# An encoder layer in one kernel: probability copies split between two engines, operand splits moved into earlier pauses, the last output tile in halves

### Which function is being tuned?

```python
def _layer(x, pos, lw, cache):
    h = _rmsnorm(x, lw['g_pre_mix'])
    q_mla, ckv, kpe, q_swa, k_swa, v_swa, gates = _mixer_inputs(
        h, pos, lw['w_in'], lw['g_q'], lw['w_uq'], lw['g_kv'])
    ...
    branches = jnp.stack([o_mla, o_swa], axis=2)       # softmax attention: latent, and sliding window
    proj = jnp.einsum('btnc,ncd->btnd', branches, lw['w_branch'])
    mixed = jnp.sum(gates * proj, axis=2) @ lw['w_out']
    x = x + _rmsnorm(mixed, lw['g_post_mix'])
    h2 = _rmsnorm(x, lw['g_pre_ffn'])
    gu = h2 @ lw['w_gate_up']                          # 1024 x 5632
    f = (jax.nn.silu(gu[..., :D_FF]) * gu[..., D_FF:]) @ lw['w_down']
    x = x + _rmsnorm(f, lw['g_post_ffn'])
    return x, (ckv, kpe, buf_k, buf_v)
```

### What was edited?

Five edits. The copies of transposed probabilities are shared out: units 768 or 1024 wide are copied half by ScalarE and half by VectorE, units of `("mla_p", 0)` by VectorE alone, all others by ScalarE as before. The splits of FFN operands 0 and 1 move from after the output projection's last tile to ahead of (ScalarE) and inside (VectorE) its first tile, operand 2's split and a difference move ahead of the last tile's parts, and ScalarE does a Sqrt on a constant before the first tile. Twelve identity transposes follow the first `h_turn`. The last output tile is finished and stored in two halves, by two DMA queues. A scratch tile becomes bfloat16 and moves.

```diff
+def turned_by(u):
+    kind, a, _ = UNITS[u]
+    if kind == "mla_p" and a >= 2:
+        return "both"
+    return "dve" if (kind, a) == ("mla_p", 0) else "act"
...
-    junk_m = area("junk_m", [P, D], 30720)
+    junk_m = area("junk_m", [P, D], 32768, BF16)
...
             def pt_copy(u):                                   # ScalarE
                 w = unit_width(u)
+                if turned_by(u) == "dve":
+                    return
                 act.wait_ge(pt_full, u + 1)
                 if u >= 2:
                     act.wait_ge(pv_done, u - 1)
-                if w > 2 * P:
-                    act.activation(probs_T[:, u % 2, 0:2 * w].rearrange("p (c n) -> p c n", c=2), ps[:, 4:6, 0:w],
-                                   ACT.Copy).then_inc(pt_rdy, 1)
+                if turned_by(u) == "both":
+                    to, src = (probs_T[:, u % 2, 0:w], ps[:, 4, 0:w])
                 else:
...
+                act.activation(to, src, ACT.Copy).then_inc(pt_act, 1)
...
             for t in range(TILES):
                 wo_square(0, t)
 
+            act.activation(sd_h[:, 7:8], eps_c[:, 0:1], ACT.Sqrt)
             act.wait_ge(w_used, WO0 + 4)
             split_hi(0, 16 * (GU0 // 4 + 1))
             split_hi(1, 16 * (GU0 // 4 + 1))
+            op_split_hi(0)
+            op_split_hi(1)
...
-            op_split_hi(0)
-            op_split_hi(1)
+            op_split_hi(2)
             h2_hi_copies(TILES - 1)
-            op_split_hi(2)
             act.activation(ssq_h[:, 7:8], eps_c[:, 0:1], ACT.Silu)
...
+            act.wait_ge(y_rdy, TILES + 1)
+            act.dma_start(y_rows(TILES - 1)[:, 512:1024], f_t[:, TILES - 1, 512:1024]).then_inc(y_st, 16)
...
             h_turn(0)                                         # TensorE
+            for n in range(12):
+                pe.transpose(ps[:, 4, 0:P], ident[:], ident[:])
...
+            def pt_copy(u):                                   # VectorE
+                w = unit_width(u)
+                if turned_by(u) == "act":
+                    return
+                dve.wait_ge(pt_full, u + 1)
+                if u >= 2:
+                    dve.wait_ge(pv_done, u - 1)
+                if turned_by(u) == "both":
+                    to, src = (probs_T[:, u % 2, w:2 * w], ps[:, 5, 0:w])
+                else:
+                    to, src = (probs_T[:, u % 2, 0:2 * w], ps[:, turn_banks(u)[0], 0:2 * w])
+                dve.tensor_copy(to, src).then_inc(pt_dve, 1)
...
                 if 1 <= i < NU + 1:
                     normalise(i - 1)
+                if 2 <= i < NU + 2:
+                    pt_copy(i - 2)
...
                 if t:
                     h2_lo_parts(t - 1)
+                else:
+                    op_split_lo(0)
+                    op_split_lo(1)
...
-            op_split_lo(0)
-            op_split_lo(1)
             difference("m5", 1)
+            difference("m6", 1)
+            op_split_lo(2)
             h2_lo_parts(TILES - 1)
             dve.wait_ge(w_used, WO0 + 8)
             dve.tensor_tensor(sums(0), rows_at(1, 0), rows_at(1, 1), ALU.add).then_inc(sc_sum, 1)
-            op_split_lo(2)
-            difference("m6", 1)
...
-                dve.scalar_tensor_tensor(out=f_t[:, t, :], in0=f_t[:, t, :], scalar=r_z[:, 0, c], in1=x1_r[:, t, :],
-                                         op0=ALU.mult, op1=ALU.add).then_inc(y_rdy, 1)
+                for cols in ((slice(0, D),) if t < TILES - 1 else (slice(0, 512), slice(512, D))):
+                    dve.scalar_tensor_tensor(out=f_t[:, t, cols], in0=f_t[:, t, cols], scalar=r_z[:, 0, c],
+                                             in1=x1_r[:, t, cols], op0=ALU.mult, op1=ALU.add).then_inc(y_rdy, 1)
```

More of the change, by code:

```diff
@@ L183, in turned_before, with turned_count @@
     return max((v for v in range(u) if set(turn_banks(v)) & set(turn_banks(u))), default=None)
+def turned_by(u):
[3 more added lines that the diff above has]
+    return "dve" if (kind, a) == ("mla_p", 0) else "act"
+def turned_count(u, who):
+    return sum(turned_by(v) in (who, "both") for v in range(u + 1))
 def probs_place(u):
@@ L459, in build_layer @@
             sem(n) for n in ("probs_rdy", "s_full", "s_nm", "s_exp", "s_inv", "s_norm"))
-        pt_full, pt_rdy, pv_done, o_hi, o_lo = (
-            sem(n) for n in ("pt_full", "pt_rdy", "pv_done", "o_hi", "o_lo"))
+        pt_full, pt_act, pt_dve, pv_done, o_hi, o_lo = (
+            sem(n) for n in ("pt_full", "pt_act", "pt_dve", "pv_done", "o_hi", "o_lo"))
         c_full, c_nm, c_exp, c_inv, c_norm = (sem(n) for n in ("c_full", "c_nm", "c_exp", "c_inv", "c_norm"))
@@ L561, in job_copies, with pt_copied @@
             return [(v_p[:, n, :], bank[:, :])]
+        def pt_copied(eng, u):
+            if turned_by(u) != "dve":
+                eng.wait_ge(pt_act, turned_count(u, "act"))
+            if turned_by(u) != "act":
+                eng.wait_ge(pt_dve, turned_count(u, "dve"))
         def o_copies(k, hi):
@@ L692, in _ @@
                 load(u % 4, wdn_v[:, 2 * k:2 * k + 2, half * 512:(half + 1) * 512], 512)
-            for t in range(TILES):
+            for t in range(TILES - 1):
                 sp.wait_ge(y_rdy, t + 1)
                 sp.dma_start(y_rows(t), f_t[:, t, :]).then_inc(y_st, 16)
-            sp.wait_ge(y_st, 16 * TILES)
+            sp.wait_ge(y_rdy, TILES)
+            sp.dma_start(y_rows(TILES - 1)[:, 0:512], f_t[:, TILES - 1, 0:512]).then_inc(y_st, 16)
+            sp.wait_ge(y_st, 16 * (TILES + 1))
         @block.gpsimd
@@ L882, in pt_copy @@
                     act.wait_ge(pv_done, u - 1)
-                if w > 2 * P:
-                    act.activation(probs_T[:, u % 2, 0:2 * w].rearrange("p (c n) -> p c n", c=2), ps[:, 4:6, 0:w],
-                                   ACT.Copy).then_inc(pt_rdy, 1)
-                else:
-                    act.activation(probs_T[:, u % 2, 0:2 * w], ps[:, turn_banks(u)[0], 0:2 * w], ACT.Copy).then_inc(pt_rdy, 1)
+                if turned_by(u) == "both":
+                    to, src = (probs_T[:, u % 2, 0:w], ps[:, 4, 0:w])
+                else:
+                    to, src = (probs_T[:, u % 2, 0:2 * w], ps[:, turn_banks(u)[0], 0:2 * w])
+                act.activation(to, src, ACT.Copy).then_inc(pt_act, 1)
             def o_evac(u):
@@ L1001, in _, with op_split_hi @@
                 split_hi(j, 16 * ((WO0 + 4 + j) // 4 + 1), wo_hi[:, j, :])
+            def op_split_hi(m):
+                kind, p = PRODUCTS[m]
+                if kind in DIFFERENCES:
+                    act.wait_ge(op_diff, difference_count(kind, p))
+                else:
+                    s = pair_slots(p)[kind == "m3"]
+                    act.wait_ge(w_raw[s % 4], 16 * (s // 4 + 1))
+                if p > 1:
+                    act.wait_ge(op_used, product_count(kind, p - 1))
+                act.activation(op_parts(kind, p)[0][:], op_source(kind, p), ACT.Copy).then_inc(op_hi_rdy, 1)
             def wo_square(half, t):
@@ L1044, in _ @@
                                bias=eps_c[:, 0:1]).then_inc(h2_sd, 1)
[L1045 to L1054, removed]
             def read_product(n):
@@ L1339, in turn @@
                 if turned_before(u) is not None:
-                    pe.wait_ge(pt_rdy, turned_before(u) + 1)
+                    pt_copied(pe, turned_before(u))
                 for c in range(2):
@@ L1353, in outputs @@
                 pt = probs_T[:, u % 2, 0:2 * w].rearrange("p (c n) -> p c n", c=2)
-                pe.wait_ge(pt_rdy, u + 1)
+                pt_copied(pe, u)
                 before = last_in_bank(g)
@@ L1716, in normalise @@
                 dve.tensor_tensor(to, to, inv_c[:, cols].unsqueeze(2).to_broadcast([P, 2, nk]), ALU.mult).then_inc(s_norm, 1)
+            def pt_copy(u):
[8 more added lines that the diff above has]
+                else:
+                    to, src = (probs_T[:, u % 2, 0:2 * w], ps[:, turn_banks(u)[0], 0:2 * w])
+                dve.tensor_copy(to, src).then_inc(pt_dve, 1)
             def o_evac(u):
@@ L1848, in _, with op_split_lo @@
             dve.wait_ge(wo_in, 16 * (TILES + 2))
+            def op_split_lo(m):
+                kind, p = PRODUCTS[m]
+                dve.wait_ge(op_hi_rdy, m + 1)
+                hi, lo = op_parts(kind, p)
+                dve.tensor_tensor(lo[:], op_source(kind, p), hi[:].bitcast(F32), ALU.subtract).then_inc(op_lo_rdy, 1)
             def wo_gain(half, t):
@@ L1887, in _ @@
                                          op0=ALU.mult, op1=ALU.mult).then_inc(h2_norm, 1)
[L1888 to L1892, removed]
             def difference(kind, p):
```

### What did one profiled run look like?

How to read it: one execution, slowest core, us unless ns; L and a number is a source line. 1 busy time by engine, 2 the same in 40 slices (tenths; PEclk the granted TensorE clock), 3 DMA queues, 4 the chain that set the end, 5 groups by cost and what they waited for, 6 DMA issues and landing times.

```text
span 904.7 us, 13767 instructions
## 1 busy us (share of the span) xinstructions
PE 884.0 (98%) x5501; PEld 802.5 (89%) x5501; DVE 485.6 (54%) x745; ACT 389.0 (43%) x772; POOL 75.8 (8%) x73
## 2 busy tenths in 40 slices
PE   8999999999999988999999999999999999999997
PEld 7888999999976767998789999999999998888885
DVE  5522533334354455564679877777777774343124
ACT  5211422344453565452666454544454443332112
POOL 0300297230030000000000000000000000000000
PEclk9999999999999999999999999999999999999999
DMA  7623245253230001654512333322233326222202
GB/s 270 183 72 91 77 129 169 70 145 104 86 70 1 2 1 40 200 181 175 198 71 70 93 94 95 93 78 78 80 93 94 93 83 242 72 74 90 70 23 117
DMA packets 101455, 91.97 MB, mean 102 GB/s; under 512 B 8480, under 2 KB 85296, under 8 KB 101248
## 3 DMA queue, kind: packets, MB, share of 16 engines
q1 hardware_dynamic: 95216, 86.45, 30.7%
q10 hardware_dynamic: 5280, 2.72, 1.1%
q0 software_dynamic: 896, 1.92, 0.7%
HBM read 79.60 MB, written 12.40 MB: 102 GB/s over the span
## 4 chain that ended last, share of the span: by engine, by line
PE 90%; DVE 5%; ACT 3%; DMA 1%; issue 1%; SPq 0%; ACTq 0%; DVEq 0%
PE ps L1153 26%; PE ps L1155 26%; PE ps L1154 26%; PE ps L1333 2%; PE ps L1382 1%; PE ps L1344 1%; PE ps L1429 1%; PE ps L1303 1%; PE ps L1376 1%; PE ps L1307 1%; DVE nm_c L1706 1%; ACT probs L875 1%; PE ps L1404 1%; PE ps L1414 1%; DMA raw<-in_w_in 1%
## 5 line engine op out<-in xcount | busy, mean ns | idle before, releaser
L1642 DVE TENSOR_TENSOR wlo<-raw,whi 128x1024 fp32r<-128x1024 f32 x59 | 78.8, 1338 | 204.6 <-ACT whi L802 197.1
L802 ACT ACTIVATE whi<-raw 128x1024 fp32r<-128x1024 f32 x59 | 62.1, 1057 | 179.8 <-PE ps L1155 177.8
L1153 PE MATMUL ps<-h_hi,wlo 128*128 128x320 f32 x288 | 90.7, 315 | 0.0
L1155 PE MATMUL ps<-h_hi,whi 128*128 128x320 f32 x288 | 88.9, 309 | 0.0
L1154 PE MATMUL ps<-h_lo,whi 128*128 128x320 f32 x288 | 88.9, 309 | 0.0
L1153 PE MATMUL ps<-sc_hi,t_lo 128*128 128x320 f32 x252 | 77.9, 309 | 1.7 <-DVE t_lo L1892 1.7
L1155 PE MATMUL ps<-sc_hi,t_hi 128*128 128x320 f32 x252 | 77.8, 309 | 0.0
L1154 PE MATMUL ps<-sc_lo,t_hi 128*128 128x320 f32 x252 | 77.8, 309 | 0.0
L1054 ACT ACTIVATE t_hi<-wd 128x512 fp32r<-128x512 f32 x84 | 52.8, 629 | 58.1 <-DVE wd L1905 53.7
L1153 PE MATMUL ps<-whi,gu_lo 128*128 128x512 f32 x190 | 74.0, 390 | 0.2 <-DVE gu_lo L1977 0.2
L1155 PE MATMUL ps<-whi,gu_hi 128*128 128x512 f32 x190 | 73.9, 389 | 0.0
(11 more groups left out here) (305 smaller groups left out, 2139.2 us busy)
## 6 DMA issues: line engine op xcount, KB each, us to landing
raw<-in_w_gate_up SPq DMA_DIRECT2D x44, 512.0 KB, 3.8
raw<-in_w_down SPq DMA_DIRECT2D x22, 512.0 KB, 3.7
raw<-in_w_in SPq DMA_DIRECT2D x16, 512.0 KB, 4.0
raw<-in_w_in SPq DMA_DIRECT2D x12, 480.0 KB, 5.2
gates_scratch<-gate_s SPq DMA_DIRECT2D x16, 320.0 KB, 2.4
gate_r<-gates_scratch SPq DMA_DIRECT2D x8, 640.0 KB, 4.1
raw<-in_w_branch SPq DMA_DIRECT2D x8, 512.0 KB, 5.1
raw<-in_w_out SPq DMA_DIRECT2D x8, 512.0 KB, 5.9
```

Source lines behind the costliest of these rows:

```text
L802: act.activation(whi[:, r % 2, :] if to is None else to, raw[:, r, :], ACT.Copy).then_inc(w_hi, 1)
L1153: pe.matmul(out, left[1], right[0], start=first, stop=False, skip_group_check=not own_group)
L1155: return pe.matmul(out, left[0], right[0], start=False, stop=last, skip_group_check=not own_group)
L1642: dve.tensor_tensor(lo[:, place, :], raw[:, r, :], hi[:, place, :].bitcast(F32), ALU.subtract).then_inc(w_lo, 1)
```

### How fast was the old version?

| | before |
|---|---|
| time, median of 3 | 906.82 us |
| profiled execution: its own time, its span | 906.51 us, 904.7 us |
| TensorE busy in the span | 884.0 us (98%) |
| VectorE, ScalarE, GpSimd busy | 485.6, 389.0, 75.8 us |
| TensorE busy, 0 to 50 us | 45.91 of 50 |
| TensorE busy, 300 to 340 us and 340 to 360 us (attention) | 36.88 of 40, 17.25 of 20 |
| TensorE busy, 440 to 460 us (output projection) | 18.50 of 20 |
| TensorE busy, 480 to 500 us (start of the FFN) | 18.32 of 20 |

### Faster or slower?

The edit hardly moved the run time (-0.44%).

The changed kernel takes 902.50 us, the median of six runs (902.16 to 903.13), against 906.56 us for the kernel before (six runs, 905.91 to 907.01): 4.06 us less, ratio 0.9956 with a 95% interval of 0.9945 to 0.9966. The profiled execution took 903.12 us and spans 901.3 us, 3.4 us less than the 904.7 us of before, so this trace shows somewhat less than the medians do. All times here are of fast executions; one slow one of the kernel before, 1765.92 us, is left out of the medians. TensorE is busy 885.1 us (884.0 before, the twelve transposes are in it), VectorE 491.9 us (485.6), ScalarE 385.4 us (389.0).

What follows compares the result with a forecast made beforehand. TensorE, busy 884.0 of 904.7 us, was taken as the bound, so only its pauses could shrink. Gains of 1.2 + 1.1 + 0.9 + 0.7 + 0.4 = 4.3 us took 906.8 to 902.5 us, range 900.5 to 904.8.

Steps and rivals of the forecast that it cites:

- Attention: Attention loop: halving the 768-wide copy of 0.71 us, once in each of four rounds, gains 4 x 0.3 = 1.2 us.
- the 256-wide copies would gain nothing: Attention: 512-wide copies stay with ScalarE on their loop, so moving the 256-wide ones should gain nothing.
- The new copies on VectorE: Attention, strongest way to slower: twelve copies delay row maxima, costing 6 us, 908.5 us; slower by over 0.2%: chance 0.02.
- The output projection: Chain to its first normalised tile: 1.1 us of a 1.28 us table load is exposed; the early Sqrt removes 1.1.
- VectorE's idle time in the first tile: Output projection: VectorE idles 1.54 us for the second norm, room for 1.28 us of moved splits.
- The FFN's start: TensorE's 1.7 us wait for VectorE: moved splits take out 1.28 us, less about 0.4 for work now ahead: 0.9 less.
- The start: Kernel start: twelve transposes fill most of TensorE's 1.56 us pause; if the clock holds, about 1.0 returns, counted as 0.7 us.
- The last store: Last output tile: VectorE's 1.28 us stays as long, but the second half's store is smaller: 0.4 us less.

### Why was the prediction right, and the step that was not?

The forecast was 902.5 us from five separate pauses of TensorE, and the time is 902.50 us: 4.06 us less, where 4.3 were forecast. The main cause is that TensorE, busy 98% of the span, had its few pauses shortened in different stages, and no later stage gave anything back. The copies of transposed probabilities shared between ScalarE and VectorE, alone, took 1.7 us off, the Sqrt on a constant ahead of the output projection's first tile, alone, 1.1, the operand splits moved into earlier pauses, alone, 0.6, and the twelve identity transposes after the first row tile's, alone, 0.35 (by medians; the last two are within the noise of the times). These add up to 3.8 us. The last output tile in halves was not run by itself; it shows 0.46 us in the trace, and the whole then comes to 4.2 us, a little over the 4.06 measured and within the noise. That the total came out to a hundredth is luck: in the traces attention gave 0.26 us more than forecast, the output projection and the start of the FFN 0.17 and 0.16 us less, the worth of the twelve transposes is not settled, and the kernel before was itself 0.26 us quicker over six runs than over the three that the forecast started from.

Attention, forecast at 1.2 us (four rounds, 0.3 each, for halving the 768-wide copies): right in mechanism, under-sized. A round is one step of the pipeline, from one group of transposes on TensorE to the next. Each of the four lost 0.36 or 0.37 us (from 6.03 to 5.66 us in one of them, from 5.12 to 4.76 in the last), 1.46 us in all. ScalarE's half takes 0.39 us instead of 0.71, and the gap from its end to TensorE's next transposes shrank from 0.14 to 0.09 us besides. That the 256-wide copies would gain nothing held: with the shared copies alone a round of 512- and 256-wide units takes 4.05 us, 4.04 before.

The new copies on VectorE, priced at 6 us should they delay the row maxima: twelve copies of 0.42, 0.55 and 0.68 us add to VectorE's busy time (485.6 to 491.9 us), but none is in the chain, and each row maximum in the chain still starts 0.02 us after the scores that it waits for. ScalarE exponentiates first and ends its half later (at 319.56 us, VectorE's at 318.94, in the first of the four rounds).

The output projection, forecast at 1.1 us for the exposed table load: right in mechanism, a little over-sized. With the early Sqrt alone the chain from the end of the first tile's last matmul to the transposes of its normalised rows fell from 6.92 to 5.98 us, 0.94. The load and the Sqrt behind it, 1.59 us together, left that chain, but a sum of 0.16 us and a multiplication of 0.60 us on VectorE, which the load had hidden, came into it. In the Trainium skill, the page "ScalarE: Activation LUTs", section "What ACT_TABLE_LOAD costs", gives 1283 ns for the load and another 1380 ns of drain for a switch. The trace agrees with the load (1.28 us) and not with the drain: in the kernel before the load starts at 446.10 us, 0.02 us after the last ScalarE instruction's end, and the Sqrt follows 0.01 us after the load. The measurement decides.

VectorE's idle time in the first tile as room for two splits: right. With the splits moved alone, TensorE's wait there stayed at 1.5 us.

The FFN's start, forecast at 0.9 us (1.28 less in VectorE's queue, 0.4 given back by the work now ahead of the output projection's last parts): right in mechanism, a little over-sized. The stretch from the transposes of the output projection's fifth tile to TensorE's last wait shrank from 24.47 to 23.73 us, and TensorE's wait fell from 1.7 to 0.9 us. VectorE's last part of that tile starts 0.34 us later after those transposes, and from there to its last split ahead of the wait it needs 1.08 us less. The times of that part alone (ratio 0.9985 to 1.0004) do not separate it from nothing; the wait in its trace does.

The start, forecast at 0.7 us: this is the step that was not right, since it took one execution for all. It held that TensorE's pause of 1.56 us is followed by a fall of the clock, and that transposes which fill the pause win most of it back. A fall does cost 0.9 us: TensorE's transposes of the fifth row tile come 17.82 and 17.73 us after those of the first in the two traces that have one, 16.85 to 16.91 in the other six. But the clock also held in four traces without the twelve transposes. Their worth can therefore only be a share of 0.9 us: the times show 0.35 us when they were added alone, and 0.60 when they alone were taken out of the changed kernel (3.46 us less than the kernel before instead of 4.06), and neither difference clears its intervals. The one run without them in the changed kernel whose mean granted clock was 1.000 took 902.32 us, within the changed kernel's own range (902.16 to 903.13). In the profiled pair itself the start shows the opposite sign. The clock held after the change, which saved 0.97 us, but the 44 transposes ahead of the first tile ended so late in that execution that the first tile's own started at 9.36 us instead of 8.07, which cost 1.29. That fits this trace's showing 3.4 us where the medians show 4.06.

The last store, forecast at 0.4 us for its smaller size: 0.46 us in the trace. The second half is issued 0.14 us later after the norm than the whole tile was, and the span ends 0.60 us sooner after that issue (2.46 us instead of 3.06). The store's size and its queue changed together, so which of the two gave this is not shown. VectorE's pass over the tile, held to stay at 1.28 us, took 1.42 in halves.

### What carries over to other kernels?

When one engine is busy 98% of the time, list its waits with the chain that leads to each, and price each edit only by what stands in that chain; four of five sums here were right within 0.3 us that way. A table load can be moved to where its engine idles by one activation on a constant, but look for what the load was hiding. A fall of the clock or a late warm-up in one trace is a sample: compare the same stretch in several executions before an edit is priced by it. Do not let transposes that only keep the array busy run past the moment when real work is ready: with 32 instead of 44 of them ahead of the first tile, the kernel before took 905.37 us instead of 906.82.

### What did the runs show of the hardware?

TensorE's clock fell to its lower level (granted clock 0.50, that is 1.2 of 2.4 GHz) in some executions and not in others of nearly the same program, at two places in mid-kernel. (It also falls at the end of all eight traces, once TensorE has done its last matmul: in the kernel before from about 902.2 us, so the stretch from 11 to 15 us that stands with its profile is not the only one below 1.00.) The first is at the start, after TensorE had stood still for 1.56 us in one trace and 1.09 us in another (0.6 us after it had resumed in the one, about 2 us after it in the other); with pauses of 1.60, 1.35, 1.25 and 0.98 us at the same place in four other traces it held. The second was not expected: near 347 us in attention, after rounds in which TensorE waits for the softmax. It is seen in the profiled executions of the kernel with the early Sqrt alone and of the one with 32 transposes. Two windows of the latter:

```profile
344.00:346.00 2.00, 1.51 (x10) 0.91 (x10) 1.81 (x6) 1.40 (x6) 0.00 (x0) 1.00 0.00 0
...
348.00:350.00 2.00, 2.00 (x11) 1.39 (x9) 1.00 (x3) 0.31 (x1) 0.00 (x0) 0.50 0.00 0
```

In that execution four score matmuls took 2.01 us where they take 1.07 otherwise. The round, from 346.16 to 351.25 us, took 5.09 us instead of 4.04, and 5.14 us in the trace with the early Sqrt alone: a fall there costs about 1.1 us.

The identity transposes at the start also run at two rates. In the kernel before, TensorE starts 7 or 8 of them in each microsecond up to 5 us and 12 from there on; in the profiled execution of the kernel after it starts 6 to 8 up to 8 us and 11 from there on. The granted clock reads 1.00 in both stretches, so these traces do not show the clock as the cause. In the Trainium skill, the page "TensorE: Matmul & The Clock Gate", section "What's actually happening", says that the array starts at the lower clock and that the moment at which it rises differs from run to run, by half a microsecond either way. Such a difference is seen here in the rate of the transposes, but a wider one: at about 5 us against about 8. The measurement decides.
